# Convolution kernels stored once and expanded on load, GpSimd's tables held back, router's copies put first

### What does this kernel compute?

```python
def reference(x, ...):
    for layer in range(DEPTH):            # 2
        if layer % 2 == 0:
            mixed = mixer_ab(x, ...)      # attention and gated MLP, projected
            x = layer_norm(ALPHA * x + mixed, ...)
            ffn = swiglu(x, ffn_w_gate[i], ffn_w_up[i], ffn_w_down[i])
            x = layer_norm(ALPHA * x + ffn, ...)
        else:
            mixed = mixer_c(x, ...)       # S5, see below
            x = layer_norm(ALPHA * x + mixed, ...)
            ffn = moe_swiglu(x, router_w[i], ...)   # logits, top 2 of 8, experts
            x = layer_norm(ALPHA * x + ffn, ...)

# mixer_c, for each direction:
        lam_bar = jnp.exp(lam * dt)
        b_bar = ((lam_bar - 1.0) / lam)[..., None] * bmat
        bu = jnp.einsum('gpc,bsgc->bsgp', b_bar, uc)
        _, states = lax.associative_scan(_ssm_combine, (a, bu), reverse=reverse, axis=1)
        y = y + jnp.einsum('gcp,bsgp->bsgc', cmat, states).real
```

### What was edited?

The convolution kernel of a tile, 15 lags x 16 columns on 128 partitions, is stored in DRAM once, by one DMA of 960-byte rows. Before, it was stored eight times, shifted by one lag each, in 512-byte pieces, so that the matrix stood ready in DRAM. The shifts are now made on the way back: eight DMAs, each filling 16 partitions of all 64 groups with 128-column windows of the stored rows. Before, one DMA of 4 KB rows loaded all of it. The second FFN chunk's first two weights are ordered ahead of the S5 constants. GpSimd's first table waits until DVE has made the powers, and its second and third until the FFN input's low parts are there. ACT copies the router's transposed rows before it splits the first expert's weights, and DVE takes its share of those splits after the routing.

```diff
@@ -268,11 +268,11 @@
         y_pieces = [y_d[1 + i * P:1 + (i + 1) * P, :] for i in range(2 * MT)]
         w1_d = dram("w1_d", (KT, P, 16 * P))
         w2_d = dram("w2_d", (KT, P, 2 * 2 * PR * (L + 1) * CG))
-        t_d = dram("t_d", (KT, P, 8 * P))
+        k_d = dram("k_d", (KT, P, (2 * L - 1) * CG))
 
         names = """const_in x_in win_in0 win_in1 win_in2 win_in3 ident_in wout_in lamdt_in s5_in
             dve_step pool_step
-            p1_ok w1_early w1_bt w1_ok p1t_ps p1t_sb q_out b0_in q_in0 q_in1 bt_in c_in0 c_in1 bz_in0 bz_in1 c_ps
+            p1_ok p2_ok w1_early w1_bt w1_ok p1t_ps p1t_sb q_out b0_in q_in0 q_in1 bt_in c_in0 c_in1 bz_in0 bz_in1 c_ps
             w2_out kgen_ps kext_sb s5_w2 s5_kx w1_out t_out
             proj_ps proj_sb rope_ok qkT_ps qkT_sb sc_ps sc_sb mx_ok exp_ok p_ok
             pT_ps pT_sb pv_ps gelu_ok vn_ok pa_ok rec_ok sv_ps bo_ok bT_ps op_ps attn_ok
@@ -313,7 +313,10 @@
                 if k == 3:
                     sp.wait_ge(s["ffn_tile"], MT)
                 sp.dma_start(w1_at(k), w1_d[k]).then_inc(s[f"wk_in{k}"], 16)
-            sp.dma_start(Tb.rearrange("z k g n -> z k (g n)"), t_d.rearrange("k z n -> z k n")).then_inc(s["t_in"], 16)
+            for j in range(L):
+                at = (L - 1 - j) * CG
+                sp.dma_start(Tb[j * CG:(j + 1) * CG].rearrange("c k g n -> c (k g) n"),
+                             k_d.rearrange("k (g c) m -> c (k g) m", c=CG)[:, :, at:at + P]).then_inc(s["t_in"], 16)
             for k in range(4):
                 sp.wait_ge(s["wk_used"], k + 5)
                 sp.dma_start(wb[:, k], w2_d[k]).then_inc(s[f"wk_in{k}"], 16)
@@ -392,6 +395,9 @@
                     sp.wait_ge(s["kgen_ps"], k - 1)
                 sp.dma_start(Bz[k % 2].rearrange("z a b c d -> z (a b c d)"), a["s5_bz"][k]).then_inc(s[f"bz_in{k % 2}"], 16)
 
+            for j in range(2):
+                sp.wait_ge(s["ffn_gu_lo"], 1 + j)
+                load_ffn(1, j)
             sp.wait_ge(s["op_ps"], 2)
             load_c(0)
             load_c(1)
@@ -406,14 +412,9 @@
 
             def store_t(k):
                 sp.wait_ge(s["kext_sb"], 2 * k + 2)
-                for j in range(L):
-
-                    dst = t_d[k, j * CG:(j + 1) * CG].rearrange("c (g n) -> g c n", g=8)
-                    sp.dma_start(dst, kext[:, L - 1 - j:2 * L - 1 - j, :]).then_inc(s["t_out"], 16)
-
-            for j in range(2):
-                sp.wait_ge(s["ffn_gu_lo"], 1 + j)
-                load_ffn(1, j)
+                sp.wait_ge(s["s5_kx"], k + 1)
+                sp.dma_start(k_d[k], kext.rearrange("z l c -> z (l c)")).then_inc(s["t_out"], 16)
+
             for c in range(NCH):
                 if c + 2 < NCH:
                     sp.wait_ge(s["ffn_gu_lo"], 2 * c + 3)
@@ -441,7 +442,7 @@
             sp.wait_ge(s["ffn_dn_lo"], NCH)
             sp.wait_ge(s["w2_out"], 16 * KT)
             sp.wait_ge(s["w1_out"], 16 * KT)
-            sp.wait_ge(s["t_out"], 16 * L * KT)
+            sp.wait_ge(s["t_out"], 16 * KT)
 
             def load_expert(turn, e, items):
                 for i in items:
@@ -522,6 +523,7 @@
             pool.wait_ge(s["sv_ps"], 1)
             pool.wait_ge(s["bo_ok"], 1)
             load_bt(1, Bt)
+            pool.wait_ge(s["p2_ok"], 1)
             w1_pool(w1q[0], w1q[1], w1_t, lambda: load_q(1, w1q[1]))
             pool.sem_inc(s["w1_early"], 1)
             store_w1(0, w1q[0])
@@ -532,6 +534,7 @@
                 if k < POOL_W1:
                     pool.wait_ge(s[f"q_in{k % 2}"], 16 * ((k + 1) // 2))
                     pool.wait_ge(s["bt_in"], 16 * k)
+                    pool.wait_ge(s["x1_lo"], 4)
                     w1_pool(w1q[k % 2], Bt, w1_t, lambda: load_bt(k + 1, Bt))
                     pool.sem_inc(s["w1_early"], 1)
                 else:
@@ -544,7 +547,7 @@
                     ln_params(1)
             pool.wait_ge(s["w1_out"], 16 * KT)
             pool.wait_ge(s["w2_out"], 16 * KT)
-            pool.wait_ge(s["t_out"], 16 * L * KT)
+            pool.wait_ge(s["t_out"], 16 * KT)
             pool.wait_ge(s["ffn_tile"], MT)
             for x in range(2):
                 pstep(pool.tensor_copy(A8[:, :, x, 0], a8[:, :, x, 0]))
@@ -1011,7 +1014,7 @@
                 kk = k // 2
                 return ps[32 * p:32 * p + 32, 4 - 2 * (k % 2) + g2, kk * P:(kk + 1) * P]
 
-            pe.wait_ge(s["t_in"], 16)
+            pe.wait_ge(s["t_in"], 16 * L)
             for k in range(KT):
                 for p in range(PR):
                     for g2 in range(2):
@@ -1182,7 +1185,7 @@
             def kext_out(k):
                 act.wait_ge(s["s5_kx"], k + 1)
                 if k:
-                    act.wait_ge(s["t_out"], 16 * L * k)
+                    act.wait_ge(s["t_out"], 16 * k)
                 act.copy(kext[:, 0:L - 1].rearrange("z l c -> z (l c)"), ps[:, 6, P:2 * P - CG]).then_inc(s["kext_sb"], 1)
                 act.copy(kext[:, L:2 * L - 1].rearrange("z l c -> z (l c)"), ps[:, 6, CG:P]).then_inc(s["kext_sb"], 1)
 
@@ -1353,9 +1356,9 @@
 
             for n, v in (("silu_ok", 1), ("hT_hi", 1), ("dn_hi", 1), ("gu_hi", 2)):
                 act.sem_inc(s[n], v * NCH)
+            copy_xT(3)
             for j in range(2):
                 split_hi(act, NCH, j, (MOE_ITEM0 + j) % R, uses(1, j))
-            copy_xT(3)
 
             act.wait_ge(s["gap_ok"], 1)
             act.activation(rt[:, :, 1:2], rt[:, :, 0:1], ACT.Exp).then_inc(s["gap_exp"], 1)
@@ -1636,6 +1639,8 @@
                     order = slice(0, L + 1) if d == 0 else slice(L, None, -1)
                     tt(p2[:, x, :, d], pcv[0][:, :, d, :, order], pcv[1][:, :, d, :, order], op)
 
+            dve.sem_inc(s["p2_ok"], 1)
+
             def norm(n, add_rest, meanwhile=None):
 
                 for m in range(MT):
@@ -1709,7 +1714,7 @@
 
                 dve.wait_ge(s["kgen_ps"], k + 1)
                 if k:
-                    dve.wait_ge(s["t_out"], 16 * L * k)
+                    dve.wait_ge(s["t_out"], 16 * k)
                 tt(kext[:, L - 1], ps[:, 6, 0:CG], Dd[:, k], ADD)
                 tt(kext[:, L - 1], ps[:, 6, 2 * P - CG:2 * P], kext[:, L - 1], ADD)
                 dve.sem_inc(s["s5_kx"], 1)
@@ -1836,9 +1841,6 @@
 
             for n, v in (("h_ok", 1), ("hT_lo", 1), ("dn_lo", 1), ("gu_lo", 2)):
                 dve.sem_inc(s[n], v * NCH)
-            for j in range(2):
-                split_lo(dve, NCH, j, (MOE_ITEM0 + j) % R)
-
             lg, mx8 = rt[:, :, 8:16], rt[:, :, 16:24]
             tpf, m1, m2 = rt[:, :, 24:32], rt[:, :, 32:40], rt[:, :, 40:48]
             for v in (posx, selx, slotx):
@@ -1868,6 +1870,8 @@
             ts(many, ps[:, 7, 2 * NE:3 * NE], float(P), None, ALU.is_gt)
             dve.wait_ge(s["hot_ok"], 1)
             dve.sem_inc(s["route_ok"], 1)
+            for j in range(2):
+                split_lo(dve, NCH, j, (MOE_ITEM0 + j) % R)
 
             dve.wait_ge(s["gap_exp"], 1)
             ts(rt[:, :, 2:3], rt[:, :, 1:2], 1.0, None, ADD)
```

### What did one profiled run look like?

The page is one execution under the profiler, slowest core; times in us unless marked ns, Lnnn a source line. Parts: engine busy times, 40 slices in busy tenths (PEclk is TensorE's granted clock), DMA queues, the critical chain, the costliest instruction groups (busy, mean ns, idle before and its releaser), DMA issues.

```text
span 1342.0 us, 18230 instructions
## 1 busy us (share of the span) xinstructions
PE 1210.0 (90%) x6604; PEld 963.8 (72%) x6604; DVE 1115.0 (83%) x1127; ACT 753.2 (56%) x752; POOL 160.5 (12%) x174
## 2 busy tenths in 40 slices
PE   7986699989557695899999999999999999999993
PEld 4453577768457585788888888888888888888782
DVE  8788989987548746698898898898998898989986
ACT  1450334343123444577777777777777777777762
POOL 0046400000060003730000000000000000000010
PEclk9988799999766696999999999999999999999997
DMA  8375888899697755499999999999999999999940
GB/s 304 109 271 177 251 307 297 281 331 311 195 370 310 308 199 208 159 389 377 378 379 379 367 372 363 384 381 364 389 379 356 388 379 361 377 384 377 407 182 33
DMA packets 77243, 420.35 MB, mean 313 GB/s; under 512 B 9224, under 2 KB 22280, under 8 KB 31624
## 3 DMA queue, kind: packets, MB, share of 16 engines
q1 hardware_dynamic: 68248, 378.78, 73.1%
q0 software_dynamic: 8944, 40.90, 9.2%
HBM read 388.72 MB, written 30.93 MB: 313 GB/s over the span
## 4 chain that ended last, share of the span: by engine, by line
PE 68%; DVE 21%; DMA 5%; issue 3%; ACT 2%; SPq 1%; DVEq 0%; ACTq 0%
PE ps L637 20%; PE ps L639 19%; PE ps L638 19%; DVE mem L1412 8%; PE ps L790 3%; DVE ffn_wl L1667 2%; DMA mem<-in_s_bt 2%; PE ps L656 1%; DVE res L1419 1%; DMA mem<-in_ffn_w 1%; DVE x_tok L1419 1%; DVE sg L1412 1%; PE ps L999 1%; SPq L412 1%; DVE ln_s L1412 1%
## 5 line engine op out<-in xcount | busy, mean ns | idle before, releaser
L726 DVE TENSOR_TENSOR wl<-mem,wh 128x2048 fp32r<-128x2048 f32 x266 | 609.2, 2293 | 88.3 <-ACT wh L696 86.9
L696 ACT CAST wh<-mem 128x2048 fp32r<-128x2048 f32 x266 | 508.8, 1913 | 124.3 <-PE ps L639 123.2
L637 PE MATMUL ps<-wh,xl 128*128 128x512 f32 x712 | 286.1, 402 | 2.2 <-DVE xl L1673 2.2
L639 PE MATMUL ps<-wh,xh 128*128 128x512 f32 x712 | 278.5, 391 | 0.0
L638 PE MATMUL ps<-wl,xh 128*128 128x512 f32 x712 | 278.2, 391 | 0.0
L639 PEld LDWEIGHTS ps<-wh,xh 128*128 128x128 f32 x712 | 134.0, 188 | 28.8
L637 PEld LDWEIGHTS ps<-wh,xl 128*128 128x128 f32 x712 | 134.2, 188 | 28.3 <-DVE xl L1673 2.6
L638 PEld LDWEIGHTS ps<-wl,xh 128*128 128x128 f32 x712 | 134.4, 189 | 25.5
L637 PE MATMUL ps<-wh,hTl 128*128 128x512 f32 x352 | 138.5, 393 | 0.6
L639 PE MATMUL ps<-wh,hTh 128*128 128x512 f32 x352 | 137.5, 391 | 0.0
L638 PE MATMUL ps<-wl,hTh 128*128 128x512 f32 x352 | 137.1, 389 | 0.0
(11 more groups left out here) (266 smaller groups left out, 1520.1 us busy)
## 6 DMA issues: line engine op xcount, KB each, us to landing
mem<-in_moe_w SPq DMA_DIRECT2D x266, 1024.0 KB, 7.8
mem<-in_ffn_w SPq DMA_DIRECT2D x33, 1024.0 KB, 7.3
w_d<-mem SPq DMA_DIRECT2D x8, 1152.0 KB, 6.7
mem<-w_d SPq DMA_DIRECT2D x8, 1152.0 KB, 7.2
w_d<-mem POOLq DMA_DIRECT2D x8, 1024.0 KB, 7.0
mem<-w_d SPq DMA_DIRECT2D x8, 1024.0 KB, 9.0
mem<-in_glu_w SPq DMA_DIRECT2D x8, 1024.0 KB, 12.5
mem<-in_s_bt POOLq DMA_DIRECT2D x7, 1024.0 KB, 9.4
```

The source lines that it names most:

```text
L637: pe.matmul(o, ll, rh, start=start, stop=False)
L639: return pe.matmul(o, lh, rh, start=False, stop=stop)
L696: act.copy(wh[:, j, :], ring[:, slot, :]).then_inc(s["gu_hi" if j < 2 else "dn_hi"], 1)
L726: dve.tensor_tensor(wl[:, j, :], ring[:, slot, :], wh[:, j, :].bitcast(F32), ALU.subtract).then_inc(s["gu_lo" if j < 2 else "dn_lo"], 1)
```

### What were the times without the change?

| what | value |
|---|---|
| median of 3 runs | 1345.67 us |
| the profiled execution's own time | 1343.78 us |
| its span in the profile | 1342.0 us |
| TensorE (PE) busy | 1210.0 us, 90% |
| VectorE (DVE) busy | 1115.0 us, 83% |
| ScalarE (ACT) busy | 753.2 us, 56% |
| GpSimd (POOL) busy | 160.5 us, 12% |
| DMA | 77243 packets, 420.35 MB |
| granted PE clock, mean | 0.935 of full speed |

### Faster or slower?

The edit cost 0.67% of the run time.

The changed kernel took 1353.43 us (median of 20 runs, 1346.36 to 1360.36) against 1346.9 us for the kernel before (20 runs). The ratio is 1.0067 with a 95% interval of 1.0047 to 1.0088: slower by 6 to 7 us, where 12 us less was forecast. The profiled execution's span went from 1342.0 to 1350.1 us.

The account below looks back on a forecast made before the run. DVE was taken to mostly set the pace where the change acts, TensorE from 560 us on. Terms -14 + 10 - 2 - 3 - 2 - 3.7 + 3 made about -12 us: 1334 us, range 1318 to 1346.

Parts of the forecast that it names:

- the term for this load: Loading the 4 MB of convolution kernels back in 512-byte pieces: perhaps 40 us against 27.4, mostly behind DVE's scan, charged 3 us.
- a slower end: Kernel load of some 60 us or more: second-half state-output weights 25 us late, 1360 us; slower by over 1% had chance 0.08.
- Taking the tables from beside the powers and the norm: Before the FFN: without GpSimd's tables alongside, DVE's powers and first norm finish sooner, 14 us gained.
- the tables would take most of it back in the first two FFN chunks: First two FFN chunks: the two later tables slow about ten SBUF-only DVE operations by 1 to 2 us each, 10 us back.
- The wait for a transfer at the FFN's end: End of the FFN: one store for eight takes away perhaps 2 us of transfer waits.
- The router: Router: casts of 3.70 us no longer stand before its copies, 3.7 us gained.
- All steps up to the FFN's end: Terms for tables, early weights, store stall and transfer waits up to the FFN's end, together 11 us of gain.
- The second chunk's early weights: Second FFN chunk: weights ordered sooner end waits of about 2 us.
- The single store: Near 260 us: one store of the convolution kernel for eight takes away a stall of 3 us.

### Why was the prediction wrong?

**The main cause of the measured outcome** is the destination of the new load. The eight DMAs that bring the convolution kernels back from DRAM fill 16 partitions each, and that moves the 4 MB at 97 GB/s (3.98 MB of SyncE's queue from 384 to 425 us) where, with the old store and load put back, SyncE's queue moved 407 GB/s, one DMA over 128 partitions among it (380 to 396 us). With the same bytes and the same 512-byte pieces spread over all 128 partitions in each DMA the kernel took 1333.6 us, ratio 0.9905 to the kernel before, against 1.0067 as changed. (That variant puts other windows into the matrix than it should. It shows the price of the spread; one with the right windows over 128 partitions wasn't run.) With 16 partitions and long 4 KB rows it took 1357.5 us, at 103 GB/s. So the slow part was the partitions, not the pieces. On the kernel before, with nothing else changed, the new store and load took 1367.8 us over 16 partitions and 1344.4 over 128. The Trainium skill, page "SBUF — State Buffer", section "Door 1: The DMA port swizzle", states that a transfer's rate depends on how many of 16 SBUF ports its partitions reach, and gives 104 GB/s for partitions 0 to 15; by that rule, the 97 and 103 GB/s of these traces agree.

**The step that failed** is the term for this load. The prediction saw that the kernels are read back in 512-byte pieces, thought of 40 us in place of 27.4, and charged 3 us because DVE's scan would cover most of it. It looked at the length of the pieces and passed over the `Tb[j * CG:(j + 1) * CG]` on the other side. Both its size and its cover failed. The 27.4 us are from issue to landing, and for 14.7 of them the load stood behind others: the last weights ahead of it landed at 387.0 us, the load at 399.7. In the changed kernel it took 61.1 us from the first issue (366.1) to the last landing (427.2), and 44.5 us from the landing of the weights ahead. It cost 17.6 us between the FFN's last row (383.1 before, 376.8 after) and the first GLU product (462.9 and 474.2). The forecast did have a slower end, a load of 60 us or more that makes the second half's `w2` weights 25 us late, for 1360 us. That length came, but not that path: these weights landed 16.9 us later and cost TensorE 0.16 us.

**Why it could not hide.** The cover was reckoned from the moment the scan begins, and the load delayed that moment. TensorE's chunk inputs, 512 small products that feed the scan, ran as one block of 26.5 us before. After, they ran in four blocks with gaps of 6.8, 7.5 and 3.6 us between them, and a first one of 1.3 us. The scan needs the first half of them. It started 32.2 us after the FFN's last row instead of 22.4: 9.8 us more, of which 8.0 are the gaps of 1.3 and 6.8 us.

The gaps are late instructions. The trace lists a DMA queue of TensorE's instructions, in packets of 16 KB. TensorE ran out at 394.5, 408.3 and 422.8 us; the next packet came only at 398.6, 411.9 and 422.8 us, took 1.2 to 2.1 us, and TensorE went on 1.4 to 1.7 us behind its end. In the kernel before, the packets came at 393.9, 399.0 and 404.7 us, in the middle of the block, and there was no gap. The gaps are not a wait for the inputs' weights: those had all landed by 382.7 us, ahead of the first product at 385.9, and with the load held back until the chunk inputs were done, these ran as one block of 26.5 us. A block is 127 or 128 products with as many weight loads, some 256 instructions. The Trainium skill, page "Runtime: NRT & Kernel Launch", section "Instruction fetch mechanics", states that an engine's instructions come by a DMA queue of its own in blocks of 16 KiB or 256 instructions, with the cost of a boundary mostly hidden. The size and the spacing agree; but here the boundaries were not hidden.

The other 7.8 of the 17.6 us came behind the scan's start, most of them still from the chunk inputs, which ended at 433.0 us instead of 418.4. DVE's second scan waited 2.5 us for their second half. SyncE, which goes in order, asked for the first GLU weight at 433.4 us instead of 418.8. ScalarE waited for that weight in its own order, so the first half's state outputs ran at 447.2 us instead of 431.7, and the second half's came right behind them, another 2.5 us late. These last ones took 2.9 us longer than before, at a granted clock of 0.50 of full speed (1.2 GHz) from 459 to 474 us, where it was 0.78, part of the time at each level, from 451 to 463 us before. What lowered the clock wasn't tested.

**Steps that held.** Taking the tables from beside the powers and the norm was put at 14 us; the first product for the `w2` tables came 13.6 us sooner, in a trace that stood 2.4 us late before the change acted, so nearer 16; and the two 288-wide products took 0.95 us in place of 5.02. That the tables would take most of it back in the first two FFN chunks, 10 us, held in kind: the lead fell from 11.2 us at the first chunk to 6.9 at the third, at 3.1 to 4.3 us for operations of 1.4 and 2.3 us. The wait for a transfer at the FFN's end was to fall by 2 us and fell from 10.1 to 8.0. The router was put at 3.7 us and gave 3.5. All steps up to the FFN's end were put at 11 us of gain together and gave 6.3, or 8.7 with the late start.

**Steps that missed in size.** The second chunk's early weights were put at 2 us and ended no wait worth naming. The single store was to take away a stall of 3 us: DVE's one wait of 2.95 us for a store became two, of 2.65 and 1.79 us. A wait of 3.25 us that the sum did not have came with the change, for an S5 constant that took 11.1 us to land, beside the load of GpSimd's held table, in place of 3.7. And the FFN's gains were added up as if each stood by itself. With the new store and a load over 128 partitions alone, on the kernel before, the ratio was 1.0008 (0.997 to 1.0046). With all of the change but the store and its load it was 0.9975 (0.9939 to 1.0011), and the lead of 11 us at the first FFN chunk was gone by the fifth. Both together, with the load over 128 partitions, gave 0.9905 (0.9873 to 0.9936). The old stores in 512-byte pieces seem to hold the chunks at the transfers' pace once the chunks come sooner: with them DVE waited four times, 1.2 to 3.1 us each, for a store to land, and ScalarE waited 52.3 us for FFN weights; with the single store it was 32.6 us, and in the kernel before, with the old stores and later chunks, 25.9 us and one wait of DVE's. No run parts the two, so this is argued from the waits.

### What carries over to other kernels?

For each side of a DMA ask two things: how long its runs are, and how many partitions it spans. Splitting a tile by partitions to get the right address pattern cost three quarters of the rate here with 4 KB rows (103 against 407 GB/s), and more than half of it with 512-byte pieces (97 against 240), where splitting by columns left the partitions whole. A time from issue to landing also holds the wait in the queue: 14.7 of 27.4 us here. Last, a transfer that seems covered by one engine's work can still delay what starts that work: look for what else moves over the same DMA engines, the instructions included, before calling it hidden.

### What did the runs show of the hardware?

- Destination partitions against the rate of SyncE's queue, around this kernel's 4 MB load: 128 partitions in 4 KB rows 407 GB/s; 128 partitions in 512-byte pieces 240 GB/s with other traffic beside it; 16 partitions in 4 KB rows 103 GB/s; 16 partitions in 512-byte pieces 97 GB/s. At 16 partitions the length of the pieces hardly matters.
- The DMA share stood at 1.25 at 98 to 101 GB/s. It does not tell a slow transfer from a fast one; the GB/s beside it does.
- TensorE lost up to 7.5 us at a time (8.3 us with the new store and load alone), every 127 or 128 products with their weight loads, while such a narrow load was in flight, until a 16 KB packet of its instruction queue had come. Beside the same 4 MB over 128 partitions, in 4 KB rows or in 512-byte pieces, these products had no gap.
- A shorter gap of this kind is there beside wide transfers too. In the changed kernel with the old store and load put back, with 415 GB/s in flight, TensorE stood 3.36 us from 439.3 us on, and its instruction packet came between 440 and 442 us. A gap that ends with "issue" is worth comparing with the times of that queue.
- GpSimd and DVE slow each other when DVE reads two SBUF operands: a table's product on GpSimd grew from 2.36 to 4.3 us beside DVE's splits of the weights, and such a split from 2.29 to 4.27 us. A DVE product that reads PSUM kept its 1.37 us.
